# A hybrid mixer layer on eight cores: squares, trailing sums and head gates move from GpSimd to VectorE, the bias layout and one LayerNorm step to ScalarE

## Chip, cores and metric

The kernel runs on the 8 cores of one Trainium2 chip. The metric is the device time in microseconds of the slowest core. An engine is named as the profile names it: PE is TensorE's matmuls, DVE VectorE, ACT ScalarE, POOL GpSimd, SP SyncE, which issues most DMAs.

## What is computed

One layer with an RMSNorm, one input projection, three mixers whose outputs are gated and concatenated, one output projection, the residual and a last RMSNorm. x is 1024 x 2048, w_in 2048 x 5120, w_out 2048 x 2048, all float32. Cut to what matters:

```python
def _rmsnorm(x, g):
    y = x32 * lax.rsqrt(jnp.mean(x32 * x32, axis=-1, keepdims=True) + EPS)
    return (y * g).astype(x.dtype)

def _spatial_gating(u, v, ln_g, ln_b, w_s, b_s):          # mixer A
    u = jax.nn.gelu(u, approximate=False)
    v = _layernorm(jax.nn.gelu(v, approximate=False), ln_g, ln_b)
    mixed = jnp.einsum('gij,bnjgd->bnigd', w_s * mask[None], v) + b_s
    return u * mixed.reshape(B, S, A_WIDTH)

def _swa_sink_attention(q, k, v, sinks, rel_bias):        # mixer B, 16 q heads, 4 kv heads, window 128
    logits = jnp.einsum('bcqkgd,bcjkd->bckgqj', qb, kb) * (1.0 / math.sqrt(B_HEAD_DIM))
    logits = jnp.where(valid, logits + bias, -1e30)
    m = jnp.maximum(jnp.max(logits, axis=-1, keepdims=True), sink)
    p = jnp.exp(logits - m)
    p = p / (jnp.sum(p, axis=-1, keepdims=True) + jnp.exp(sink - m))
    return jnp.einsum('bckgqj,bcjkd->bcqkgd', p, vb)

def _multiscale_pool(xc, w_pool, scale):                  # mixer C, windows 2/4/8/16
    outs = [trailing_sum(xg[:, :, g], w) / cnt - xg[:, :, g] for g, w in enumerate(POOL_SIZES)]
    return jnp.einsum('bsgd,gde->bsge', pooled, w_pool) * scale

def reference(x, ...):
    h = _rmsnorm(x, norm_g)
    ua, va, ga, q, k, v, gb, xc, gc = jnp.split(h @ w_in, pts, axis=-1)
    mix = concat([ya * silu(ga), yb * silu(gb), yc * silu(gc)])
    return _rmsnorm(x + mix @ w_out, final_g)
```

## The kernel before

Each core computes 128 tokens and, with a halo of 64, needs 192. All weights go through every core: 56 steps of 1 MB (`STEPS`), 40 for the ten projections of 512 columns (kv, xc, q0, q1, va, ua, gb0, gb1, ga, gc; four row blocks each) and 16 for the output. To keep float32 precision a weight is split in two: ACT writes the rounded high half (`split_hi`, L413), DVE the rest (`split_lo`, L618), and PE multiplies high by high, high by low and low by high parts (L805 to L828). The raw weights have 6 slots, the halves 4. SP issues the load of step n once DVE has finished step n-6 (L265).

ACT and DVE run one loop over J from 0 to 55; in iteration J they do what the constants at the top put there (`AT_...`, `SCORES_AT` plus `TO_...`) and then the split of step J+3. PE runs step n and then the small matmuls with the same n. So an engine's order is written out by hand, and a small operation in iteration J stands ahead of the split of step J+3 on its engine.

What the change touches, by the lines of the kernel before:

- Squares of x for the token norm: ACT squares (L421), POOL adds them up in five operations (`sum_squares`, L310 to L312). Then POOL stores the small table of relative biases to HBM (L346), and SP, between the loads of steps 11 and 12, waits for that store and loads the bias tile from the table (L289). POOL adds the mask to it and copies it (L355, L356). The four softmax additions of DVE (`softmax_scores`, L648) read the tile backwards with a stride of 8 floats.
- The trailing sums of mixer C (`pool_rows_of_x`, L318 to L326): POOL multiplies by the token norm, adds four times with doubled shifts, scales, subtracts. They lie in the memory of later gates, so the SiLUs (L503) wait for a later POOL operation (`map_scaled`).
- LayerNorm of mixer A: POOL, three operations (L378 to L380). The products of the heads with their gates: POOL (L386). The broadcast of final_g: POOL (L390), after these. The products of y with final_g: POOL (L395).
- The output steps: for each quarter of the mixed rows o0, o1, o2 in turn, and o3 at the end. The quarters are turned by PE (`turn_mix`, L994) after steps 36, 37, 39 and 42; the turn after step 39 needs DVE's mix_a (L707, iteration 38), the one after step 42 its mix_c (L701).
- y0, y1 and y2 get x added by DVE (L719) when their steps are done, are squared by ACT (L520) and weighed by POOL; y3 ends the kernel with the root (L593), the scaling (L597, L774, L775) and four stores.

## Time and profile before

| what | us |
|---|---|
| device time, median of 3 runs (210.75 to 211.46) | 210.9 |
| the profiled execution, device time | 209.09 |
| its span on the slowest core (205.4 to 207.3 on the eight) | 207.3 |
| PE, DVE, ACT, POOL busy in that span | 192.1, 174.0, 152.8, 67.7 |
| mean rate of the DMAs over the span | 302 GB/s |

The page shows the slowest core of one profiled execution, here core 2; cores 2 and 4 have the same span. Busy time is a share of the whole span and hides that the kernel goes through stages; a stretch is read by what ends each engine's idle time. A busy PE is a modelled figure, as matmuls are pipelined. Where the timeline merges neighbouring instructions of one kind ("x3"), the time is that of all of them, and the shape that of the first.

### The profile page before, as it was taken

The page shows a single profiled execution, that of the slowest core. Times are in us where ns is not written, and L with a number is a line of the kernel's source. Part 1 is how long each engine was busy: PE and PEld are TensorE (multiplying, and loading weights), DVE is VectorE, ACT ScalarE, POOL GpSimd, SP SyncE. Part 2 cuts the span into 40 slices and gives each one's busy share as a digit, 9 for nine tenths or more (in the row PEclk, how much of TensorE's full clock was granted, in tenths as well). Part 3 has the DMA queues.
Part 4 walks back from the last instruction along what each step waited for, and adds up shares of the span by engine and source line. Part 5 has one row for each costly group of instructions (what it writes and reads, how often), then busy time and mean ns, then how long its engine had stood idle before and what let it go on. Part 6 is the DMA issues. An engine that isn't in the chain of part 4 may idle for free.

```text
span 207.3 us, 2767 instructions; the slowest of 8 cores (205.4 to 207.3 us)
## 1 busy us (share of the span) xinstructions
PE 192.1 (93%) x1038; PEld 160.0 (77%) x1038; DVE 174.0 (84%) x147; ACT 152.8 (74%) x185; POOL 67.7 (33%) x45
## 2 busy tenths in 40 slices
PE   8779988999998999999999999999989999999950
PEld 7779978998886777867777877877878788888830
DVE  0688899997589999679979988799999968799960
ACT  3769978657279685989798999956849585777750
POOL 1040399600429996003601000894065000000520
PEclk9999999999999999999999999999999999999997
DMA  6999999999999999999999999999999999996006
GB/s 105 294 316 335 317 353 342 347 276 248 304 334 326 360 337 357 340 346 346 334 334 340 351 310 305 334 319 340 340 343 346 316 324 352 343 329 227 16 0 202
DMA packets 13567, 62.64 MB, mean 302 GB/s; under 512 B 1729, under 2 KB 2033, under 8 KB 9073
## 3 DMA queue, kind: packets, MB, share of 16 engines
q1 hardware_dynamic: 13264, 62.40, 91.9%
q8 instruction: 8, 0.13, 0.2%
q10 hardware_dynamic: 194, 0.05, 0.1%
q14 instruction: 5, 0.04, 0.1%
q0 software_dynamic: 96, 0.02, 0.1%
HBM read 61.40 MB, written 1.06 MB: 301 GB/s over the span
## 4 chain that ended last, share of the span: by engine, by line
DMA 28%; DVE 27%; ACT 14%; PE 10%; issue 9%; POOL 6%; SPq 4%; ACTq 0%; POOLq 0%; DVEq 0%
DMA w_raw<-w_dram 24%; DVE w_lo L618 21%; ACT w_hi L413 8%; POOL x_square L310 4%; DMA rel_table<-table_sb 3%; PE rest L823 3%; PE rest L828 3%; PE rest L824 3%; SPq L265 2%; ACT logits L457 1%; DVE y L719 1%; POOL x_square L311 1%; DVE kv_t L639 1%; POOL x_square L312 1%; ACT rest L520 1%
## 5 line engine op out<-in xcount | busy, mean ns | idle before, releaser
L618 DVE TENSOR_TENSOR w_lo<-w_raw,w_hi 128x1024 fp32r<-128x1024 f32 (+2 forms) x81 | 143.9, 1812 | 20.6 <-ACT w_hi L413 20.5
L413 ACT ACTIVATE w_hi<-w_raw 128x1024 fp32r<-128x1024 f32 (+2 forms) x81 | 111.5, 1385 | 35.3 <-DMA w_raw<-w_dram 34.9
L823 PE MATMUL rest<-w_hi,x_split 128*128 128x512 f32 x128 | 51.9, 406 | 0.1
L824 PE MATMUL rest<-w_hi,x_split 128*128 128x512 f32 x128 | 50.1, 391 | 0.0
L828 PE MATMUL rest<-w_lo,x_split 128*128 128x512 f32 x128 | 36.4, 396 | 0.9 <-DVE w_lo L618 0.9
L828 PEld LDWEIGHTS rest<-w_lo,x_split 128*128 128x128 f32 x128 | 23.4, 188 | 8.1 <-DVE w_lo L618 3.4
L823 PEld LDWEIGHTS rest<-w_hi,x_split 128*128 128x128 f32 x128 | 24.0, 188 | 5.4 <-ACT w_hi L413 0.3
L824 PEld LDWEIGHTS rest<-w_hi,x_split 128*128 128x128 f32 x128 | 24.1, 188 | 4.5
L823 PE MATMUL quad<-w_hi,mix_hi 128*128 128x512 f32 x64 | 25.2, 394 | 0.0
L824 PE MATMUL quad<-w_hi,mix_lo 128*128 128x512 f32 x64 | 24.9, 390 | 0.0
L828 PE MATMUL quad<-w_lo,mix_hi 128*128 128x512 f32 x64 | 18.3, 389 | 0.0
L395 POOL TENSOR_TENSOR y<-y,final_g_sb 128x512 f32<-128x512 f32 x3 | 4.5, 1498 | 38.4 <-ACT rest L520 38.4
L805 PE MATMUL rest<-x_split,w_hi 128*128 128x384 f32 x64 | 14.6, 367 | 2.4 <-DVE x_split L610 1.3
L828 PEld LDWEIGHTS quad<-w_lo,mix_hi 128*128 128x128 f32 x64 | 12.0, 188 | 2.5
L805 PEld LDWEIGHTS rest<-x_split,w_hi 128*128 128x128 f32 x64 | 11.8, 206 | 2.8 <-DVE x_split L610 1.4
L824 PEld LDWEIGHTS quad<-w_hi,mix_lo 128*128 128x128 f32 x64 | 12.0, 188 | 2.4
L823 PEld LDWEIGHTS quad<-w_hi,mix_hi 128*128 128x128 f32 x64 | 12.0, 188 | 2.4
L610 DVE SCALAR_TENSOR_TENSOR x_split<-x_raw,consts_sb,x_split 128x192 fp32r<-128x192 f32 x16 | 7.9, 537 | 5.4 <-ACT x_split L403 5.4
L310 POOL TENSOR_TENSOR x_square<-x_square 128x768 f32<-128x768 f32 x3 | 8.2, 2743 | 10.4 <-issue 10.2
L805 PE MATMUL quad<-x_split,w_hi 128*128 128x288 f32 x64 | 10.3, 302 | 0.0
L812 PEld LDWEIGHTS rest<-x_split,w_lo 128*128 128x128 f32 x64 | 9.2, 206 | 0.5 <-DVE w_lo L618 0.4
L812 PE MATMUL rest<-x_split,w_lo 128*128 128x192 f32 x64 | 9.4, 286 | 0.0
(133 smaller groups left out, 198.2 us busy)
## 6 DMA issues: line engine op xcount, KB each, us to landing
w_raw<-w_dram SPq DMA_DIRECT2D x35, 1024.0 KB, 13.5
w_raw<-w_dram SPq DMA_DIRECT2D x38, 512.0 KB, 13.4
w_raw<-w_dram SPq DMA_DIRECT2D x8, 256.0 KB, 8.9
x_raw<-x_t_dram SPq DMA_DIRECT2D x3, 384.0 KB, 10.3
out_dram<-y SPq DMA_DIRECT2D x4, 256.0 KB, 3.6
bias<-rel_table SPq DMA_DIRECT2D x2, 256.0 KB, 7.9
maps_sb<-maps_dram SPq DMA_DIRECT2D x1, 512.0 KB, 14.4
x_raw<-x_t_dram SPq DMA_DIRECT2D x2, 192.0 KB, 4.4
```

The source lines that it names most:

```text
L265: sp.dma_start(w_raw[n % RAW_SLOTS][:, at], piece).then_inc(w_loaded[n % RAW_SLOTS][part], 16)
L310: settle(pool.tensor_tensor(x_square[:, 0:4, :], x_square[:, 0:4, :], x_square[:, 4 * c:4 * c + 4, :], ALU.add))
L311: settle(pool.tensor_tensor(x_square[:, 0:2, :], x_square[:, 0:2, :], x_square[:, 2:4, :], ALU.add))
L395: pool.tensor_tensor(y[:, c, :], y[:, c, :], final_g_sb[:, c, :], ALU.mult).then_inc(y_weighed, 1)
L413: sc.activation(w_hi[n % SPLIT_SLOTS][:, at], w_raw[n % RAW_SLOTS][:, at], ACT.Copy).then_inc(hi_done, 1)
L610: ve.scalar_tensor_tensor(out=x_split[:, k, 1, :], in0=x_raw[:, k, :], scalar=norm_g_sb[:, k:k + 1], in1=x_split[:, k, 0, :].bitcast(F32), ...
L618: ve.tensor_tensor(w_lo[n % SPLIT_SLOTS][:, at], w_raw[n % RAW_SLOTS][:, at], w_hi[n % SPLIT_SLOTS][:, at].bitcast(F32), ALU.subtract).the ...
L805: pe.matmul(banks[:, t, 0:2 * span], w_hi[n % SPLIT_SLOTS][:, at], x_split[:, kt, :, first_token:SPAN], start=kt == 0, stop=False)
L812: mm = pe.matmul(banks[:, t, 0:span], w_lo[n % SPLIT_SLOTS][:, at], x_split[:, kt, 0, first_token:SPAN], start=False, stop=kt == KT - 1)
L823: pe.matmul(bank, high(kt), hi, start=kt == 0 and not begun, stop=False)
L824: pe.matmul(bank, low(kt), hi, start=False, stop=False)
L828: mm = pe.matmul(bank, high(kt), w_lo[n % SPLIT_SLOTS][:, G * k:G * k + G], start=False, stop=kt == KT - 1)
```

## The change

The moves: the five additions of squares go from POOL to DVE, in iterations 1 to 3. The store of the table is POOL's first work after the constants, and the broadcast of the rows (L340) comes behind it and behind the split of step 2. SP loads the bias raw into the memory of the logits, and ACT lays it out, mask and order included, in iteration 13; DVE's additions then read it in order. The trailing sums go to DVE as seven parts at iterations 12 to 15. The first LayerNorm operation goes to ACT (iteration 32), the products of the heads to DVE (iterations 33 and 35). The turning of the probabilities, their copy and the value products come one iteration later, the swaps of sums at 27 and 33. The own tokens are turned together after step 10. The output runs o0 and o1 by quarter, then all of o2, then all of o3. The SiLUs and the map of mixer C wait for a semaphore of the trailing sums. Cut to its core:

```diff
 STEPS = tuple((g, c) for g in PROJECTIONS for c in range(4)) + tuple(
-    (g, c) for c in range(4) for g in ("o0", "o1", "o2")) + tuple(("o3", c) for c in range(4))
+    (g, c) for c in range(4) for g in ("o0", "o1")) + tuple((g, c) for g in ("o2", "o3") for c in range(4))
...
 SCORES_AT = (15, 18, 21, 24)
 
-TO_SOFTMAX, TO_EXP, TO_PROBS, TO_COPY, TO_VALUES = 1, 3, 5, 6, 8
+TO_SOFTMAX, TO_EXP, TO_PROBS, TO_COPY, TO_VALUES = 1, 3, 6, 7, 9
 TO_ATTENDED = TO_VALUES + 1
 AT_GELU = SCORES_AT[3] + TO_EXP + 1
 AT_LN = AT_GELU + 2
-AT_SWAP = (25, 30)
+AT_SWAP = (27, 33)
 AT_SGU = 36
 AT_SILU = (AT_LN + 1, AT_LN + 2, last_step("ga") + 1, last_step("gc") + 1)
 AT_MIX = (AT_SILU[2] + 2, AT_SILU[3] + 1)
+AT_MIX_B = (33, 35)
+AT_POOLED = (12, 12, 13, 13, 14, 14, 15)
 AT_POOL_MAP = 39
 AT_MIX_TURN = (36, 37, 39, 42)
 AT_BIAS, AT_MAPS, AT_OWN = 11, 22, 10
+AT_LAY = 13
 
 
...
-        bias = place("bias", [P, 2, P, HEADS // 2])
+        bias = place("bias", [P, 2, HEADS // 2, P])
...
+        bias_raw = place("bias_raw", [P, P, HEADS // 2], offset=at_logits)
...
                     sp.wait_ge(table_stored, 16 * 2)
                     for t in range(2):
-                        sp.dma_start(bias[CHUNK * t:CHUNK * t + CHUNK, 1, :, :].rearrange("p s m -> p (s m)"),
+                        sp.dma_start(bias_raw[CHUNK * t:CHUNK * t + CHUNK, :, :].rearrange("p s m -> p (s m)"),
...
-            def sum_squares():
-
-                for c in range(1, 4):
-                    pool.wait_ge(x_squared, c + 1)
-                    settle(pool.tensor_tensor(x_square[:, 0:4, :], x_square[:, 0:4, :], x_square[:, 4 * c:4 * c + 4, :], ALU.add))
-                settle(pool.tensor_tensor(x_square[:, 0:2, :], x_square[:, 0:2, :], x_square[:, 2:4, :], ALU.add))
-                pool.tensor_tensor(x_square[:, 0, :], x_square[:, 0, :], x_square[:, 1, :], ALU.add).then_inc(squares_summed, 1)
-
-            def pool_rows_of_x():
-
-                pool.wait_ge(xc_summed, 1)
-                pool.wait_ge(rstd_done, 2)
-                settle(pool.tensor_tensor(xc_t[:], xc_t[:], rstd_row[:, SPAN - XC:SPAN].unsqueeze(1).broadcast_to([P, 4, XC]), ALU.mult))
-                for g, (src, dst) in enumerate(((xc_t, pool_a), (pool_a, pool_b), (pool_b, pool_a), (pool_a, pool_b))):
-                    by = 2 ** g
-                    at = 2 * by - 1
-                    settle(pool.tensor_tensor(dst[:, g:4, at:XC], src[:, g:4, at:XC], src[:, g:4, at - by:XC - by], ALU.add))
-                for g, src in enumerate((pool_a, pool_b, pool_a, pool_b)):
-                    settle(pool.tensor_tensor(src[:, g, HIST:XC], src[:, g, HIST:XC], inv_sb[:, g, :], ALU.mult))
-                for g, src in enumerate((pool_a, pool_b)):
-                    settle(pool.tensor_tensor(xc_t[:, g::2, HIST:XC], src[:, g::2, HIST:XC], xc_t[:, g::2, HIST:XC], ALU.subtract))
-
...
-            all_rows = rows_sb[:].rearrange("p r d -> p (r d)")
-            pool.wait_ge(row_loaded, 16)
-            pool.partition_broadcast(all_rows, all_rows[0:1, :]).then_inc(broadcast_done, 1)
-            pool.wait_ge(broadcast_done, 1)
-
-            sum_squares()
             pool.wait_ge(table_copied, 1)
             for t in range(2):
                 pool.dma_start(table[t].rearrange("(i x) m -> x i m", i=2),
                                table_sb[:, :, HEADS // 2 * t:HEADS // 2 * t + HEADS // 2]).then_inc(table_stored, 16)
 
+            all_rows = rows_sb[:].rearrange("p r d -> p (r d)")
+            pool.wait_ge(row_loaded, 16)
+            pool.wait_ge(lo_done, split_count(2, 1))
+            pool.partition_broadcast(all_rows, all_rows[0:1, :]).then_inc(broadcast_done, 1)
+            pool.wait_ge(broadcast_done, 1)
+
             pool.wait_ge(consts_loaded, 16)
+            pool.wait_ge(bias_ready, 3)
             for m in range(2):
                 set_sinks(m)
...
             pool.wait_ge(sink_set, 2)
-            pool.wait_ge(bias_loaded, 16 * 2)
-            pool.tensor_scalar(bias[:, 0, CHUNK:P, :], bias[:, 1, CHUNK:P, :], mask_sb, None, ALU.add).then_inc(bias_ready, 1)
-            pool.tensor_copy(bias[:, 0, 0:CHUNK, :], bias[:, 1, 0:CHUNK, :]).then_inc(bias_ready, 1)
-            pool.wait_ge(bias_ready, 2)
-            pool_rows_of_x()
...
-            pool.wait_ge(ln_inv, 1)
-            settle(pool.tensor_scalar(va[:], va[:], rstd_ln[:], shift_ln[:], ALU.mult, ALU.add))
+            pool.wait_ge(ln_shifted, 1)
             settle(pool.tensor_tensor(va[:], va[:], ln_g_sb, ALU.mult))
             pool.tensor_tensor(va[:], va[:], ln_b_sb, ALU.add).then_inc(ln_done, 1)
             pool.wait_ge(ln_done, 1)
 
-            for half, i in enumerate(MIX_B):
-                pool.wait_ge(gated[i], 1)
-                pool.wait_ge(attended_done, half + 1)
-                pool.tensor_tensor(mix[i][:], mix[i][:], attended[:, half, :], ALU.mult).then_inc(mixed[i], 1)
-            for i in MIX_B:
-                pool.wait_ge(mixed[i], 1)
             pool.wait_ge(final_g_loaded, 16)
             pool.partition_broadcast(final_row, final_row[0:1, :]).then_inc(final_g_ready, 1)
             pool.wait_ge(final_g_ready, 1)
...
+            def lay_bias():
+
+                sc.wait_ge(bias_loaded, 16 * 2)
+                raw = bias_raw[:, ::-1, :].rearrange("p s m -> p m s")
+                sc.activation(bias[:, 0, :, 0:CHUNK], raw[:, :, 0:CHUNK], ACT.Identity, bias=mask_sb).then_inc(bias_ready, 1)
+                sc.activation(bias[:, 0, :, CHUNK:P], raw[:, :, CHUNK:P], ACT.Copy).then_inc(bias_ready, 1)
+                sc.activation(bias[:, 1, :, :], raw, ACT.Copy).then_inc(bias_ready, 1)
...
+            def layer_shift():
+                sc.wait_ge(ln_inv, 1)
+                sc.activation(va[:], va[:], ACT.Identity, bias=shift_ln[:], scale=rstd_ln[:]).then_inc(ln_shifted, 1)
...
-                    sc.wait_ge(map_scaled, 1)
+                    sc.wait_ge(pooled, 1)
...
+                if J == AT_LAY:
+                    lay_bias()
...
+                if J == AT_LN + 2:
+                    layer_shift()
...
+            def add_squares(c):
+
+                ve.wait_ge(x_squared, c + 1)
+                settle(ve.tensor_tensor(x_square[:, 0:4, :], x_square[:, 0:4, :], x_square[:, 4 * c:4 * c + 4, :], ALU.add))
+                if c == 3:
+                    settle(ve.tensor_tensor(x_square[:, 0:2, :], x_square[:, 0:2, :], x_square[:, 2:4, :], ALU.add))
+                    ve.tensor_tensor(x_square[:, 0, :], x_square[:, 0, :], x_square[:, 1, :], ALU.add).then_inc(squares_summed, 1)
...
-                    ve.wait_ge(bias_ready, 2)
+                    ve.wait_ge(bias_ready, 3)
...
-                                 bias[:, :, ::-1, 2 * m:2 * m + 2].rearrange("p c s a -> p a c s"), ALU.add
+                                 bias[:, :, 2 * m:2 * m + 2, :].rearrange("p c a s -> p a c s"), ALU.add
...
                 ve.tensor_tensor(xc_t[:], quad[:, :, 0:XC], kv_part[:, :, 0:XC], ALU.add).then_inc(xc_summed, 1)
+
+            def pool_rows_of_x(part):
+
+                if part == 0:
+                    ve.wait_ge(xc_summed, 1)
+                    ve.wait_ge(broadcast_done, 1)
+                    settle(ve.tensor_tensor(xc_t[:], xc_t[:], rows_of(XC), ALU.mult))
+                elif part < 5:
+                    src, dst = ((xc_t, pool_a), (pool_a, pool_b), (pool_b, pool_a), (pool_a, pool_b))[part - 1]
+                    g, by = part - 1, 2 ** (part - 1)
+                    at = 2 * by - 1
+                    settle(ve.tensor_tensor(dst[:, g:4, at:XC], src[:, g:4, at:XC], src[:, g:4, at - by:XC - by], ALU.add))
+                elif part == 5:
+                    for g, src in enumerate((pool_a, pool_b)):
+                        settle(ve.tensor_tensor(src[:, g::2, HIST:XC], src[:, g::2, HIST:XC], inv_sb[:, g::2, :], ALU.mult))
+                else:
+                    for g, src in enumerate((pool_a, pool_b)):
+                        last = ve.tensor_tensor(xc_t[:, g::2, HIST:XC], src[:, g::2, HIST:XC], xc_t[:, g::2, HIST:XC], ALU.subtract)
+                    last.then_inc(pooled, 1)
+
+            def mix_heads(i):
+
+                ve.wait_ge(gated[MIX_B[i]], 1)
+                ve.wait_ge(attended_done, i + 1)
+                ve.tensor_tensor(mix[MIX_B[i]][:], mix[MIX_B[i]][:], attended[:, i, :], ALU.mult).then_inc(mixed[MIX_B[i]], 1)
...
+                if J in (1, 2, 3):
+                    add_squares(J)
...
+                for part, at in enumerate(AT_POOLED):
+                    if J == at:
+                        pool_rows_of_x(part)
...
+                for i in range(2):
+                    if J == AT_MIX_B[i]:
+                        mix_heads(i)
...
+                pe.wait_ge(pooled, 1)
...
                 for c in range(3):
-                    if n == AT_OWN + c:
+                    if n == AT_OWN:
...
```

## Rows read from the trace of the kernel before

**Rows 1.** The page, part 1: busy us, share of the span, instructions.

```profile
PE 192.1 (93%) x1038; PEld 160.0 (77%) x1038; DVE 174.0 (84%) x147; ACT 152.8 (74%) x185; POOL 67.7 (33%) x45
```

**Rows 2.** Stretches of core 2 in us; last columns: granted clock, DMA share, GB/s.

```profile
...
41.00:44.00 3.00, 3.00 (x26) 3.00 (x26) 3.00 (x4) 1.60 (x3) 0.00 (x0) 1.00 1.02 272
44.00:47.00 3.00, 3.00 (x25) 2.92 (x25) 3.00 (x4) 1.66 (x2) 0.00 (x0) 1.00 0.89 291
47.00:50.00 3.00, 3.00 (x16) 2.57 (x15) 2.37 (x3) 2.54 (x3) 0.00 (x0) 1.00 1.04 242
50.00:53.00 3.00, 3.00 (x14) 2.44 (x13) 2.41 (x3) 1.64 (x4) 0.00 (x0) 1.00 0.97 270
...
56.00:110.00 54.00, 52.44 (x271) 40.21 (x270) 47.91 (x31) 44.28 (x60) 24.71 (x15) 1.00 1.00 341
110.00:131.00 21.00, 21.00 (x138) 16.59 (x137) 17.88 (x19) 19.95 (x26) 1.50 (x3) 1.00 1.00 325
131.00:154.00 23.00, 21.93 (x108) 17.80 (x107) 22.87 (x20) 15.48 (x12) 12.57 (x5) 1.00 1.01 336
...
```

**Rows 3.** ACT's high halves, core 2: one group by shape, one timeline row.

```profile
L413 ACT ACTIVATE w_hi<-w_raw 128x2048 fp32r<-128x2048 f32 x35 | 66.7, 1913 | 16.4 <-DMA w_raw<-w_dram 16.3
...
69.49 1.92 ACT L413 ACTIVATE w_hi<-w_raw 128x2048 fp32r<-128x2048 f32 x1 [1.67 <-DMA w_raw<-w_dram]
```

**Rows 4.** The chain that ended last, core 2: start us, us, what.

```profile
98.00 12.97 DMA w_raw<-w_dram
...
131.07 2.41 DVE w_lo L618
...
153.21 0.61 DVE mix_a L707
```

**Rows 5.** Core 2: the output steps as a stretch; the tail's timeline.

```profile
154.28:199.60 45.32, 44.97 (x203) 36.64 (x201) 39.72 (x28) 32.30 (x32) 7.14 (x3) 1.00 0.79 266
...
201.19 0.49 DVE L774 TENSOR_SCALAR y<-y,rstd_y 128x512 f32<-128x512 f32 x1 [0.21 <-POOL y L395]
```

**Rows 6.** SP, core 2: wait (us, times, longest); bias issue (timeline).

```profile
SPq L289 <- DMA rel_table<-table_sb: 5.6, 1, 5.6
...
43.69 1.15 SPq L289 DMA_DIRECT2D bias<-rel_table  x2
```

**Rows 7.** DVE, core 2: halves from 22 to 40 us (min/median/max); two groups.

```profile
L618 DVE TENSOR_TENSOR w_lo<-w_raw,w_hi x9: 1211/1617/2859, 24.0 to 39.3; 128x1024 fp32r<-128x1024 f32 x9
...
L648 DVE TENSOR_TENSOR logits<-quad,bias 128x512 f32<-128x512 f32 x4 | 4.5, 1133 | 0.0
...
L711 DVE TENSOR_TENSOR mix_lo<-rest,mix_hi 128x512 fp32r<-128x512 f32 x4 | 2.7, 676 | 0.0
```

**Rows 8.** DVE's timeline, core 2: start, us, instruction, [idle before, releaser].

```profile
24.01 17.62 DVE L618 TENSOR_TENSOR w_lo<-w_raw,w_hi 128x1024 fp32r<-128x1024 f32 x10 [0.91 <-ACT w_hi L413]
...
65.89 11.24 DVE L618 TENSOR_TENSOR w_lo<-w_raw,w_hi 128x1024 fp32r<-128x1024 f32 x6
...
89.33 2.29 DVE L618 TENSOR_TENSOR w_lo<-w_raw,w_hi 128x2048 fp32r<-128x2048 f32 x1 [3.02 <-ACT w_hi L413]
...
131.07 6.53 DVE L618 TENSOR_TENSOR w_lo<-w_raw,w_hi 128x2048 fp32r<-128x2048 f32 x2 [1.19 <-ACT w_hi L413]
...
138.79 7.79 DVE L618 TENSOR_TENSOR w_lo<-w_raw,w_hi 128x2048 fp32r<-128x2048 f32 x3
...
157.00 3.19 DVE L618 TENSOR_TENSOR w_lo<-w_raw,w_hi 128x2048 fp32r<-128x2048 f32 x1 [0.38 <-ACT w_hi L413]
```

**Rows 9.** POOL's timeline, core 2: LayerNorm, a head product, the broadcast.

```profile
130.85 1.29 POOL L379 TENSOR_TENSOR va<-va,rows_sb 128x512 f32<-128x512 f32 x1
...
139.01 3.21 POOL L386 TENSOR_TENSOR mix_b<-mix_b,attended 128x512 f32<-128x512 f32 x1 [0.25 <-DVE attended L668]
...
152.25 5.94 POOL L390 PARTITION_BROADCAST final_g_sb<-final_g_sb  x1 [10.02 <-issue]
```

**Rows 10.** PE's timeline, core 2: the transposes of mix_c.

```profile
163.04 0.66 PE L994 MATMUL rest<-ident,mix_c 128*128 128x128 f32 x4 [0.33 <-DVE mix_c L701]
```

4 lines of the change are left out of this document (2 added, 2 removed).

## The prediction

> **What bounds the kernel now.** I read the busy times first, then the stretches, then the chain that ended last, and only then single engines. All rows are of core 2, one of the two slowest. The busy times [rows 1] name no bound: PE 93%, DVE 84%, ACT 74%. The stretches [rows 2] do. From 56 to 110 us the 16 DMA engines have a share of 1.00 at 341 GB/s, and in the whole run 16.3 us of ACT's idle time before the full-size high halves ends with a landing weight [rows 3]: up to about 110 us the weight stream sets the pace, and what DVE, ACT or POOL do beside it is free as long as the raw slots are given back in time. The chain [rows 4] then changes hands: load of step 29 (98.0 to 111.0), ACT until the low half at 131.07 (ACT is busy 19.95 of the 21 us from 110 to 131, the exponentials, GELUs, SiLUs and table loads among the splits), DVE until 153.8 (22.87 of 23 us busy from 131 to 154), where mix_a, at 153.21 for 0.61 us, lets PE turn it and go on. From 154.28 to 199.60 PE is busy 44.97 of 45.32 us [rows 5]: the 16 output steps, 2.8 us each with what lies between them, run without a gap worth naming, while the stream needs 3.1 us for a step's 1 MB. PE started late and hardly idles again. After it stand 7.7 us of root, scaling and store. So the end is the sum of five pieces: the stream to step 29, ACT, DVE to mix_a, PE, the tail.
>
> **The change part by part.**
>
> The profiled execution took 209.09 us (span 207.3 and 1.8 around it); the median of the runs shown is 210.9, 1.8 above it. I work out a difference and put it on the median.
>
> *Table store first, bias load without a wait (stream).* Now POOL stores the table only behind its five adds of squares, so SP stands 5.6 us before the bias load and issues it at 43.69 with all later weights behind it [rows 6]. Afterwards the store follows the table copy at once and SP finds it done. What is that worth? Between 41 and 53 us the stream makes 272, 291, 242 and 270 GB/s against 341 [rows 2]: (69+50+99+71)/341 x 3 us = 2.5 us lost, the most that can come back. The least is the idle share alone, 0.11 x 3 = 0.3 us at 44 to 47, because elsewhere the engines were busy, only slower. The first two stretches (1.05 us) lie in the starved time; the last two hold the bias load itself, which stays the same transfer of 0.5 MB. I take 0.7, between the idle share and the starved stretches. The gain moves the landing of step 29, and everything behind it: **-0.7** (-2.5 to -0.3). The rows show the stretch of the bias load, whose descriptors start at steps of 32 bytes, at 242 GB/s with a share of 1.04, so the engines were slow on it rather than without work [rows 2]. The Trainium skill (DMA: Bandwidth & Descriptors, How a descriptor splits into AXI transactions) says that a descriptor off a 256-byte boundary costs only the unused bytes of its first piece; an estimate from that page is 6% at most for these of 4 KB. By that rule the load itself is not what is slow, the whole dip would belong to the starved queue, and the sum would be that of the first rival below.
>
> *Squares on DVE.* Three adds of 768, one of 384, one of 192 elements: at the shortest half's 1211 ns per 1024 elements [rows 7], 3.4 us before the splits of steps 4 to 6. Removed is what POOL's adds cost DVE: the ten halves from 24.01 took 17.62 us instead of 10 x 1.21 [rows 8], 5.5 us. The broadcast of the rows moves behind step 2 and may hold DVE for up to a broadcast's busy time. All of it is under the stream; without that cover it would be a gain of 2.1 us less that hold. 0.
>
> *Bias laid out by ACT, before its split of step 16.* 2048 elements per partition in three instructions: at least 1.91 us, one full split [rows 3]. At most that plus the strided price: VectorE's add with the strided bias takes 1133 ns, one of the same size without it 676 [rows 7], 0.46 us per 512 elements, so 3.7 us. The row speaks for the upper end, as this read has the same stride. Issued at 43.69 or sooner, the bias is there long before this place, and the split behind it, at 69.49, waits 1.67 us for its weight anyway [rows 3]; the rest comes out of ACT's later waits for the stream. 0; without that cover up to +2. In return four softmax adds lose 0.46 us each, where DVE waits for ACT (3.02 us at 89.33) [rows 8]: 0.
>
> *Trailing sums on DVE, iterations 12 to 15.* Nine instructions, 2998 elements at 2.29 us per 2048 (the split at 89.33, [rows 8]): 3.3 us, and 0.1 each, 4.2 us; all operands lie in SBUF, so if something held them they could cost twice that, but POOL has only two tiny copies then. Removed: the six splits from 65.89 took 11.24 us instead of 4 x 1.21 + 2 x 2.29 = 9.4 [rows 8], 1.8 us of holds (what POOL held before them is not counted). Net at most +2.4 us on DVE, with 3.02 us of waiting for ACT behind it. PE needs the sums only for the pooled map after step 39. 0; if DVE had no slack there, +2.4, and at the doubled price +6.6. The moved own-token transposes, later probability turns and earlier y0, y1 sums change order, not the number of instructions; the places they move past are under the stream or under PE. 0.
>
> *LayerNorm and the gates of the heads (the DVE piece, 131 to 154).* Here nothing hides. Holds first: POOL's second LayerNorm operation, its third, and the second product of the heads (first and last in [rows 9]) each hold one split: the two from 131.07 took 6.53 instead of 4.58 us, the three from 138.79 took 7.79 instead of 6.87 [rows 8], 2.9 us. Afterwards the first LayerNorm step is ACT's and POOL's two remaining operations come 0.9 us later, still in the middle of DVE's splits: two holds of about 1.0 stay, the third goes, -0.9. Added on DVE are the two products of the heads, 2 x 0.61 (as mix_a in [rows 4]): +1.2. ACT's extra operation, 0.7 us if it costs what DVE's of that size does [rows 7], sits before a split that DVE could not begin earlier because of the hold: 0. Then POOL's broadcast of final_g: it starts 10 us after POOL's last operation, at 152.25, and held the split at 157.00 (3.19 us instead of 2.29) [rows 8, 9]. It now starts near 148, ten after the add, and can hold a split ahead of mix_a: 0 to +0.9, and I take +0.4, since half of DVE's work there reads PSUM and none of it was held in the rows. PE's 0.33 us before the turn of mix_c [rows 10], behind this held split, goes. Sum **+0.4**: -0.9 + 1.2 + 0.4 - 0.3. Bounds: all holds gone, -2.9 + 1.2 - 0.3 = -2.0; both holds, the whole broadcast and ACT's 0.7 on the path, -0.9 + 1.2 + 0.9 + 0.7 = +1.9.
>
> *Output steps o0, o1 by quarter, then o2, o3.* PE does the same 16 steps and already works without a gap; the turns stay where they were in PE's order, so step 40 still waits for mix_a although its quarter is needed only at step 44. 0. In the tail y2 is now weighed earlier, and DVE's 0.21 us of waiting for POOL at 201.19 [rows 5] goes: **-0.15** (-0.2 to 0).
>
> Sum: -0.7 + 0.4 - 0.15 = -0.45 us. The profiled execution would be 208.6 and the median **210.5 us**, from 209.9 to 211.1 for this case.
>
> **The rivals.**
>
> *The stream gets the whole dip back.* The bias load is read while SP is never starved, the queue stays full and the slow packets hide: -2.5 + 0.4 - 0.15 = -2.25, 208.6 us. For it: all of 41 to 53 lies around the late bias load. Against: the engines had shares of 0.97 to 1.04 while they were slow, and the load is the same. The page on descriptors, in the Trainium skill, is the rule that speaks for it.
>
> *POOL's holds leave the DVE piece.* If the two operations fall into gaps or lose to DVE: -0.7 - 2.0 - 0.15 = -2.85, 208.0 us. For it: POOL's other product, between the two rows, met DVE's short reciprocals and held no split. Against: from 131 to 154 DVE is busy 22.87 of 23 us.
>
> *Slower: VectorE pays for what it was given in the one piece where it is the bound.* Products on DVE, both LayerNorm holds, ACT's operation and the broadcast before mix_a: +1.9, with only 0.3 back from the stream: +1.6, 212.5 us. It decides as soon as the time from step 34's split to mix_a grows by more than the stream returns. The Trainium skill (Perfetto Trace Analysis, Optimizing Scalar/DVE Operations) advises moving work off a saturated DVE, to ScalarE or even GpSimd; this change does the opposite.
>
> *The sums do not fit.* The seven parts at iterations 12 to 15 delay the splits until raw slots come back too late: +6.6 at the doubled price, less the 3.0 us of slack, less the 0.45: +3.15, 214.0 us. At the single price the slack holds them.
>
> **How the numbers follow.** About 0.3% (0.6 us) is what a measurement of this kernel can tell from no change. Forecast 0.38; whole dip back 0.17; holds gone 0.19; slower by the DVE piece 0.20; sums that do not fit 0.06. So faster 0.36, same 0.38, slower 0.26. The range reaches from the second rival to the third, 208.0 to 212.5; the last rival stays outside.
>
> **What would show it.** The stretch 41 to 53 us near 300 GB/s or more, and a load of step 29 that lands 0.7 us sooner: the stream term; at 341 the first rival. In the DVE rows two held splits and two products between step 34 and mix_a, and that stretch 0.4 us longer. PE without a gap for 45.3 us behind it. POOL idle from 37 to 110 us but for small copies; splits of steps 13 to 17 at their short time. I am wrong if PE has gaps after step 40, if ACT is late for the exponentials, or if the stream itself runs at another rate from 56 to 110 us.

## Result and profile after

The changed kernel takes 211.69 us (median of 17 runs) beside 210.65 us for the kernel before (17 runs): a ratio of 1.0055 with a 95% interval of 1.0032 to 1.0079, some 1.15 us slower. The forecast was 210.5, 0.45 us below the kernel before and too little to be told from no change. The time moved the other way; it lies inside the range, on the side of the third rival.

All rows of after are of core 2, as before. This execution took 213.85 us, the longest of the 17, and its slowest core is core 4 with a span of 212.0 us, so stretches are compared here, not totals. First the busy times, then the stretches (window, its length, the busy us of PE, PEld, DVE, ACT and POOL, then the last columns of [rows 2]):

```profile
PE 191.3 (91%) x1038; PEld 161.6 (77%) x1038; DVE 170.6 (81%) x163; ACT 156.2 (74%) x189; POOL 22.3 (11%) x24
```

```profile
41.00:44.00 3.00, 3.00 (x26) 3.00 (x25) 3.00 (x4) 1.83 (x2) 0.00 (x0) 1.00 1.01 314
44.00:47.00 3.00, 3.00 (x20) 2.65 (x19) 3.00 (x4) 1.66 (x3) 0.00 (x0) 1.00 1.04 318
47.00:50.00 3.00, 3.00 (x16) 2.54 (x15) 2.20 (x2) 1.72 (x3) 0.00 (x0) 1.00 0.99 224
50.00:53.00 3.00, 3.00 (x15) 2.49 (x14) 1.53 (x2) 2.04 (x4) 0.00 (x0) 1.00 0.96 265
56.00:110.00 54.00, 50.23 (x257) 40.45 (x256) 46.79 (x41) 47.46 (x63) 3.33 (x5) 0.97 1.00 332
...
132.26:156.97 24.71, 22.48 (x123) 17.50 (x121) 23.83 (x22) 15.91 (x13) 8.23 (x3) 1.00 1.00 331
157.44:202.22 44.78, 44.78 (x203) 36.73 (x200) 39.53 (x30) 31.81 (x32) 3.94 (x3) 1.00 0.76 252
```

POOL is relieved of two thirds of its work, and nothing is won by it. The two starved stretches recovered (272 and 291 to 314 and 318 GB/s), the two of the bias load did not (242 and 270; now 224 and 265). The DVE piece, from the end of step 34's high half to the end of mix_a, took 131.04 to 153.81 = 22.77 us before and takes 24.71 now. PE's output steps take 44.78 us without a gap instead of 45.32.

DVE's timeline in that piece, and POOL's:

```profile
132.29 2.29 DVE L605 TENSOR_TENSOR w_lo<-w_raw,w_hi 128x2048 fp32r<-128x2048 f32 x1 [1.67 <-ACT w_hi L384]
135.37 2.52 DVE L605 TENSOR_TENSOR w_lo<-w_raw,w_hi 128x2048 fp32r<-128x2048 f32 x1 [0.79 <-ACT w_hi L384]
137.82 1.79 DVE L715 TENSOR_TENSOR mix_b<-mix_b,attended 128x512 f32<-128x512 f32 x1
...
145.19 0.68 DVE L715 TENSOR_TENSOR mix_b<-mix_b,attended 128x512 f32<-128x512 f32 x1
...
148.59 3.94 DVE L605 TENSOR_TENSOR w_lo<-w_raw,w_hi 128x2048 fp32r<-128x2048 f32 x1
...
156.28 0.68 DVE L727 TENSOR_TENSOR mix_a<-mix_a,ua 128x512 f32<-128x512 f32 x1
```

```profile
135.82 3.23 POOL L357 TENSOR_TENSOR va<-va,rows_sb 128x512 f32<-128x512 f32 x1
148.22 2.30 POOL L361 PARTITION_BROADCAST final_g_sb<-final_g_sb  x1 [9.17 <-issue]
```

Step 39's low half takes 3.94 us instead of 2.29: POOL's broadcast of final_g lies beside it, ahead of mix_a ([rows 8, 9] had it at the split from 157.00, behind mix_a). The first product of the heads takes 1.79 instead of 0.68, beside POOL's LayerNorm, and DVE stands 0.79 us before step 35, whose high half now comes behind ACT's LayerNorm step.

The eight cores don't agree. From the traces, the end of step 34's high half to the end of mix_a, and the duration of step 39's low half, in us:

```
core                       0      1      2      3      4      5      6      7
before, piece          22.77  22.76  22.77  22.76  22.75  22.76  22.77  22.74
changed, piece         23.58  23.37  24.71  23.40  24.57  25.02  23.38  23.38
changed, low half 39    2.29   2.28   3.94   2.29   3.79   4.26   2.28   2.28
```

Five cores lose 0.6 to 0.8 us, three lose 1.8 to 2.3, and the time is that of the slowest core.

Core 4, the slowest here, lost still more behind mix_a. Two of its stretches, with the same columns:

```profile
155.00:158.00 3.00, 1.13 (x8) 0.97 (x8) 3.00 (x4) 0.00 (x0) 0.00 (x0) 1.00 0.95 279
158.50:161.50 3.00, 3.00 (x10) 2.42 (x9) 2.35 (x2) 2.40 (x3) 0.00 (x0) 0.50 1.01 289
```

PE, waiting for DVE, is busy 1.13 of 3 us; then the granted clock is 0.50, the lower of its two levels (1.2 GHz), and the 16 output steps take 46.17 us, 1.4 more than on core 2. Core 2 waited as long, and its clock stayed at 1.00.

The bias, ACT's three operations and the split behind them, then the first and last of the nine trailing sums and the split between:

```profile
67.36 1.28 ACT L408 ACTIVATE bias<-bias_raw,consts_sb 128x512 f32<-128x512 f32 x1
68.54 1.18 ACT L409 ACTIVATE bias<-bias_raw 128x512 f32<-128x512 f32 x1
69.63 2.12 ACT L410 ACTIVATE bias<-bias_raw 128x1024 f32<-128x1024 f32 x1
...
72.14 1.89 ACT L384 ACTIVATE w_hi<-w_raw 128x2048 fp32r<-128x2048 f32 x1
```

```profile
65.67 0.76 DVE L697 TENSOR_TENSOR xc_t<-xc_t,rstd_row 128x576 f32<-128x576 f32 x1
...
74.13 2.29 DVE L605 TENSOR_TENSOR w_lo<-w_raw,w_hi 128x2048 fp32r<-128x2048 f32 x1 [3.53 <-ACT w_hi L384]
...
80.13 0.42 DVE L708 TENSOR_TENSOR xc_t<-pool_b,xc_t 128x256 f32<-128x256 f32 x1
```

Step 16's high half starts at 72.14 instead of 69.49 [rows 3]; by step 20 the difference is gone (82.07 before, 81.96 after). In between DVE waits 3.53 us for that split, so the sums cost it nothing there.

### The profile page after: what moved, and what is told of

The parts are those of the page before. It is cut to its first block, busy times and chain, and to the rows that moved or that the text cites. A ratio compares the mean times of both kernels' runs of the same rounds, so it can differ in the third digit from the quotient of the medians.

```text
span 212.0 us, 2769 instructions; the slowest of 8 cores (206.6 to 212.0 us)
## 1 busy us (share of the span) xinstructions
PE 193.9 (91%) x1038; PEld 163.9 (77%) x1038; DVE 169.8 (80%) x163; ACT 155.6 (73%) x189; POOL 23.5 (11%) x24
## 3 DMA queue, kind: packets, MB, share of 16 engines
HBM read 61.40 MB, written 1.06 MB: 295 GB/s over the span
## 4 chain that ended last, share of the span: by engine, by line
DMA 32%; PE 22%; DVE 19%; ACT 13%; issue 6%; SPq 5%; ACTq 0%; DVEq 0%
DMA w_raw<-w_dram 32%; DVE w_lo L605 14%; PE quad L851 7%; PE quad L852 7%; PE quad L856 7%; ACT w_hi L384 7%; SPq L269 3%; DVE mix_b L715 1%; SPq L263 1%; ACT logits L436 1%; PE rest L1023 1%; ACT L482 1%; ACT L463 1%; ACT bias L408 1%; ACT bias L409 1%
## 5 line engine op out<-in xcount | busy, mean ns | idle before, releaser
L605 DVE TENSOR_TENSOR w_lo<-w_raw,w_hi 128x1024 fp32r<-128x1024 f32 (+2 forms) x81 | 134.7, 1692 | 27.5 <-ACT w_hi L384 27.2
L384 ACT ACTIVATE w_hi<-w_raw 128x1024 fp32r<-128x1024 f32 (+2 forms) x81 | 109.8, 1382 | 26.6 <-DMA w_raw<-w_dram 25.6
L851 PE MATMUL rest<-w_hi,x_split 128*128 128x512 f32 x128 | 52.3, 408 | 0.0
L852 PE MATMUL rest<-w_hi,x_split 128*128 128x512 f32 x128 | 50.9, 398 | 0.0
L856 PEld LDWEIGHTS rest<-w_lo,x_split 128*128 128x128 f32 x128 | 24.4, 192 | 6.8 <-DVE w_lo L605 1.5
L851 PEld LDWEIGHTS rest<-w_hi,x_split 128*128 128x128 f32 x128 | 24.6, 192 | 5.4 <-issue 0.2
L852 PEld LDWEIGHTS rest<-w_hi,x_split 128*128 128x128 f32 x128 | 24.6, 192 | 4.8
L851 PE MATMUL quad<-w_hi,mix_hi 128*128 128x512 f32 x64 | 26.1, 408 | 0.0
L852 PE MATMUL quad<-w_hi,mix_lo 128*128 128x512 f32 x64 | 25.6, 401 | 0.0
L490 ACT ACTIVATE mix_hi<-rest 128x512 fp32r<-128x512 f32 x4 | 2.4, 599 | 11.9 <-PE rest L1023 11.9
L366 POOL TENSOR_TENSOR y<-y,final_g_sb 128x512 f32<-128x512 f32 x3 | 5.6, 1861 | 46.3 <-ACT rest L503 46.3
L597 DVE SCALAR_TENSOR_TENSOR x_split<-x_raw,consts_sb,x_split 128x192 fp32r<-128x192 f32 x16 | 6.0, 415 | 4.2 <-ACT x_split L374 4.2
```

What stands on the lines that cost most here:

```text
L366: pool.tensor_tensor(y[:, c, :], y[:, c, :], final_g_sb[:, c, :], ALU.mult).then_inc(y_weighed, 1)
L384: sc.activation(w_hi[n % SPLIT_SLOTS][:, at], w_raw[n % RAW_SLOTS][:, at], ACT.Copy).then_inc(hi_done, 1)
L490: sc.activation(mix_hi[:, 4 * i:4 * i + 4, :].rearrange("p t s -> p (t s)"), side[i % 2], ACT.Copy).then_inc(mix_hi_done, 1)
L597: ve.scalar_tensor_tensor(out=x_split[:, k, 1, :], in0=x_raw[:, k, :], scalar=norm_g_sb[:, k:k + 1], in1=x_split[:, k, 0, :].bitcast(F32), ...
L605: ve.tensor_tensor(w_lo[n % SPLIT_SLOTS][:, at], w_raw[n % RAW_SLOTS][:, at], w_hi[n % SPLIT_SLOTS][:, at].bitcast(F32), ALU.subtract).the ...
L851: pe.matmul(bank, high(kt), hi, start=kt == 0 and not begun, stop=False)
```

## Experiments

The late broadcast and the products, the bias and the sums on POOL again ran on one chip, the others on another; the kernel before takes 213.0 us on both (medians of 212.9 to 213.3), and every ratio is to it on the same chip.

**The changed kernel and the kernel before again.** No edit.

> The changed kernel unaltered, beside the other three, for a second profile and a ratio on their chip. If the later landing of step 29 (1.2 us in the median over the cores) belongs to the change, it is seen against the kernel before's own order of loads on this chip too (step 29's high half 1 us later than with the table alone stored first); if it is the spread of the stream between executions, it is within 0.5 us of that. Broadcast of final_g: it starts some ten us after POOL's last LayerNorm operation, so where it meets a split ahead of mix_a the stretch from step 34's high half to mix_a is 24.5 us, elsewhere 23.4. Ratio to the kernel before 1.003 to 1.008.

> The kernel before, unaltered, for a profile on the chip of the other three and as a measure of what the comparison can tell. Its ratio lies within 0.998 to 1.002. If the later landing of step 29 belongs to the change, the high half of step 29 starts 1 us sooner here than in the changed kernel with the LayerNorm step later, whose stream is that of the change; if it is the spread of the stream, within 0.5 us.

Measured: 1.0054 (1.0025 to 1.0084) and 1.0008 (0.9974 to 1.0041). Step 29's high half starts at 113.09 and 113.11 us, medians over the cores: no difference in the stream to step 29 is to be seen. The 1.2 us of the first pair of profiles (111.00 to 112.22 on core 2) did not return. One profile tells such a thing to some 0.75 us: of the last experiments, whose edits lie behind step 29, the kernel before with two of them starts it at 112.36, the changed kernel with two or three at 113.10 and 113.11. Two cores of the repeated changed kernel, by the timelines of DVE and POOL, first core 2, then core 0:

```profile
149.14 2.30 POOL L361 PARTITION_BROADCAST final_g_sb<-final_g_sb  x1 [9.40 <-issue]
149.49 3.96 DVE L605 TENSOR_TENSOR w_lo<-w_raw,w_hi 128x2048 fp32r<-128x2048 f32 x1
```

```profile
149.79 2.28 DVE L605 TENSOR_TENSOR w_lo<-w_raw,w_hi 128x2048 fp32r<-128x2048 f32 x1
150.06 4.18 POOL L361 PARTITION_BROADCAST final_g_sb<-final_g_sb  x1 [9.81 <-issue]
...
153.63 2.62 DVE L605 TENSOR_TENSOR w_lo<-w_raw,w_hi 128x2048 fp32r<-128x2048 f32 x1
```

On core 2 the broadcast starts 0.35 us ahead of the split, takes 2.30 us, and the split takes 3.96. On core 0 it starts 0.27 us behind it, the split keeps its 2.28 and the broadcast takes 4.18. Whoever starts first makes the other wait, and the start hangs on POOL's idle time ahead of its broadcast, 9.27 to 10.98 us over the cores. Here the broadcast is first on cores 2 and 6 (pieces of 24.92 and 24.80 us, 23.4 to 23.5 on the others); core 6 is the slowest (212.2 us), and there the granted clock fell to 0.50 behind PE's wait as on core 4 above (16 steps of 45.76 us). The Trainium skill (SBUF — State Buffer, Who interferes with whom) says that a DVE instruction with two SBUF inputs contends with a GpSimd instruction that reads SBUF, and that the order of issue decides who blocks. These rows agree with both.

**Broadcast late.** POOL waits for mix_a before it:

```diff
+            pool.wait_ge(mixed[MIX_A], 1)
             pool.wait_ge(final_g_loaded, 16)
             pool.partition_broadcast(final_row, final_row[0:1, :])
```

> The changed kernel, with POOL's broadcast of final_g held until mix_a is made. Theory (the DVE piece pays): in the changed kernel the low half of step 39 takes 3.94 us instead of 2.29 because the broadcast runs beside it, and mix_a, and PE behind it, wait for DVE. So mix_a and PE's step 40 come 1.65 us sooner and the time is 1.5 us below that of the changed kernel, some 0.4 us below the kernel before. Rival (DVE is late for other reasons, and the hold sits in slack): step 39 takes 2.3 us, but mix_a comes less than 0.5 us sooner and the time stays 0.6 us or more above the kernel before.

Measured: 1.0011 (0.9982 to 1.0040), where the changed kernel has 1.0055. Timeline of DVE and POOL, core 2:

```profile
150.93 2.28 DVE L606 TENSOR_TENSOR w_lo<-w_raw,w_hi 128x2048 fp32r<-128x2048 f32 x1
...
156.96 0.69 DVE L728 TENSOR_TENSOR mix_a<-mix_a,ua 128x512 f32<-128x512 f32 x1
...
157.86 4.16 POOL L362 PARTITION_BROADCAST final_g_sb<-final_g_sb  x1 [16.47 <-issue]
...
160.84 5.39 DVE L606 TENSOR_TENSOR w_lo<-w_raw,w_hi 128x2048 fp32r<-128x2048 f32 x2 [0.38 <-ACT w_hi L385]
```

The piece is 23.02 to 23.06 us on all eight cores, 0.3 us more than before. The hold is gone, as the theory has it, but the time is only 0.9 us below the changed kernel's, not 1.5, and not below the kernel before. The intervals overlap a little; two kernels below that keep the hold have 1.0048 and 1.0064 on the same chip. What is gained comes from the held cores: on the others the piece is 0.3 us shorter, but PE's 16 steps, with the broadcast beside them again, take 45.30 us instead of 44.77.

**Head products on POOL again**, so the broadcast behind them as well.

```diff
-                for i in range(2):
-                    if J == AT_MIX_B[i]:
-                        mix_heads(i)
+            for half, i in enumerate(MIX_B):
...
+                pool.tensor_tensor(mix[i][:], mix[i][:], attended[:, half, :], ALU.mult).then_inc(mixed[i], 1)
```

> The changed kernel, with the two products of the heads on POOL again, where they stood, and so the broadcast behind them. Theory (the DVE piece pays for products and broadcast): DVE loses 1.79 and 0.68 us of products, gets back one held split of about 1.0, and the broadcast falls behind mix_a (-1.65): -2.5 + 1.0 - 1.65 = about -3 us from the end of step 34's high half to mix_a, the time 1.5 to 3 us below the changed kernel. If the broadcast alone matters, this gives no more than the kernel with the held broadcast (-1.5). Rival (POOL is now late with the second product and PE's turn of the quarter b1 waits for it): PE has a gap before that turn and the time is within 0.6 us of the changed kernel.

Measured: 1.0022 (0.9989 to 1.0055), the piece 22.95 us. No more than the late broadcast alone: what the products cost DVE comes back as holds, as the rows of the splits of steps 35 and 36 and of steps 37 and 38 show (5.82 and 5.57 us instead of 4.57):

```profile
137.35 5.82 DVE L611 TENSOR_TENSOR w_lo<-w_raw,w_hi 128x2048 fp32r<-128x2048 f32 x2 [0.79 <-ACT w_hi L390]
...
144.36 5.57 DVE L611 TENSOR_TENSOR w_lo<-w_raw,w_hi 128x2048 fp32r<-128x2048 f32 x2
```

**ACT's LayerNorm step one iteration later.**

```diff
-                if J == AT_LN + 2:
+                if J == AT_LN + 3:
                     layer_shift()
```

> The changed kernel, with ACT's LayerNorm step one iteration later, behind the high half of step 35, and nothing else changed. Theory (ACT's step delays the one split for which DVE now waits): DVE's wait of 0.79 us ahead of the low half of step 35 goes, the stretch from step 34's high half to mix_a falls from 23.4 us (24.5 where the broadcast meets it) by 0.6 to 0.8, the time by 0.3%. Rival (POOL's two operations, now 2 us later, each hold another split by 1 us): the stretch stays within 0.3 us.

No ratio came out of its runs; the trace decides. DVE's timeline, then POOL's, core 0:

```profile
134.30 4.67 DVE L605 TENSOR_TENSOR w_lo<-w_raw,w_hi 128x2048 fp32r<-128x2048 f32 x2 [1.67 <-ACT w_hi L384]
...
138.88 1.79 DVE L715 TENSOR_TENSOR mix_b<-mix_b,attended 128x512 f32<-128x512 f32 x1
140.59 3.38 DVE L605 TENSOR_TENSOR w_lo<-w_raw,w_hi 128x2048 fp32r<-128x2048 f32 x1
```

```profile
137.43 2.69 POOL L356 TENSOR_TENSOR va<-va,rows_sb 128x512 f32<-128x512 f32 x1 [21.92 <-ACT va L471]
...
140.20 1.63 POOL L357 TENSOR_TENSOR va<-va,rows_sb 128x512 f32<-128x512 f32 x1
```

The wait of 0.79 us ahead of step 35 is gone and step 36 is held by 1.1 us instead: the rival. The piece is 23.54 us, no shorter than 23.38.

**Bias on POOL again, sums on POOL again.** One part of the change undone in each, the plus lines standing in POOL's program:

```diff
-                if J == AT_LAY:
-                    lay_bias()
+            pool.tensor_scalar(bias[:, 0, CHUNK:P, :], bias[:, 1, CHUNK:P, :], mask_sb, None, ALU.add).then_inc(bias_ready, 1)
+            pool.tensor_copy(bias[:, 0, 0:CHUNK, :], bias[:, 1, 0:CHUNK, :]).then_inc(bias_ready, 1)
...
-                for part, at in enumerate(AT_POOLED):
-                    if J == at:
-                        pool_rows_of_x(part)
+            pool_rows_of_x()
```

> The changed kernel, with the bias laid out by POOL again and read with a stride by the softmax adds; the table is still stored first. Theory (the 4.6 us of the three instructions on ACT came out of the stream): the high half of step 16 starts 2.5 us sooner, the loads of steps 22 to 25 are issued 1.8 to 3 us sooner, step 34's high half ends 1.0 to 1.2 us sooner, and the time falls by about 1.0 us against the changed kernel. Rival (ACT's lateness is made up by step 21, as the records of the high halves show, and the later part of the stream has other reasons): step 34's high half ends within 0.3 us of the changed kernel's, and with 4 x 0.46 us more on DVE for the strided reads the time is equal or up to 0.5 us longer.

> The changed kernel, with the trailing sums on POOL again. Theory (they are free where they stand): DVE loses 4.6 us of sums at 66 to 78 us but waits for the high half of step 16 there anyway, some splits are held by POOL again (1.8 us), and step 34's split, mix_a and the time stay within 0.6 us of the changed kernel. Rival (the sums make the low halves of steps 16 to 20 late, and with them the raw slots and the stream): the loads of steps 22 to 25 are issued 1 us or more sooner, step 34's high half ends 0.5 to 1.2 us sooner, and the time falls by as much.

Measured: 1.0048 (1.0017 to 1.0079) and 1.0064 (1.0027 to 1.0100), both the changed kernel's ratio; the piece is 23.38 us (medians) in both. Both parts are free where they stand, as far as these ratios tell, though the bias took ACT 4.58 us.

**Table stored first, alone in the kernel before.** The store and its wait moved ahead of the broadcast of the rows.

```diff
+            pool.wait_ge(table_copied, 1)
+            for t in range(2):
+                pool.dma_start(table[t].rearrange("(i x) m -> x i m", i=2),
+                               table_sb[:, :, HEADS // 2 * t:HEADS // 2 * t + HEADS // 2]).then_inc(table_stored, 16)
             all_rows = rows_sb[:].rearrange("p r d -> p (r d)")
...
             sum_squares()
```

> The kernel before, with the table stored ahead of the broadcast and the squares, and nothing else changed. The prediction's term: SP no longer stands before the bias load, the starved part of the dip returns, step 29 lands 0.7 us sooner and the time falls by 0.7 (2.5 if the whole dip from 41 to 53 us goes). Rival (the dip is the bias load's own, wherever it is issued): the bias load is issued 10 us sooner, waits in the queue, the rate at 47 to 52 us is still 240 to 300 GB/s, and the time is within 0.4 us of the kernel before.

Measured: 1.033 (1.027 to 1.039). No test of the stream: the wait for the table copy now stands ahead of POOL's other work. Its timeline, core 2:

```profile
21.68 1.62 POOL L340 DMA_DIRECT2D rel_table<-table_sb  x2 [19.78 <-ACT table_sb L431]
36.28 2.52 POOL L345 PARTITION_BROADCAST rows_sb<-rows_sb  x1 [12.98 <-issue]
55.09 5.55 POOL L310 TENSOR_TENSOR x_square<-x_square 128x768 f32<-128x768 f32 x3 [16.29 <-issue]
```

The squares come at 55 us and step 12's high half at 62.9 instead of 55.3 (medians over the cores). With the broadcast and the squares behind it on POOL, the early store costs more than it brings: these moves of the change belong together. This kernel shows the hold too, without the change's other moves: on three of its cores the broadcast of final_g starts ahead of the split of step 40, which takes 3.60 to 3.77 us there, and the piece is 24.1 to 24.2 us instead of 22.7 to 22.8 on the other five; PE's 16 steps behind it take 44.7 to 44.8 us instead of 45.3.

**Bias from another source; by one load; on ACT's queue.** Three kernels, each the changed one with another load: the first plus line is the other source, the second the one load, the last two are ACT issuing the two old loads.

```diff
-    bass.AP(table.tensor, REL * (HEADS // 2) * t, [[HEADS // 2, CHUNK], [1, P * HEADS // 2]])
+    w[t, 0:CHUNK * P * HEADS // 2].rearrange("(p d) -> p d", p=CHUNK)
+    bass.AP(table.tensor, 0, [[REL * (HEADS // 2), 2], [HEADS // 2, CHUNK], [1, P * HEADS // 2]])
+                if J == 4:
+                    load_bias()
```

> The changed kernel, with the two loads of 256 KB read from rows of the weights that follow one another in memory (4 KB for each partition) and not from the stored table, whose 4 KB pieces start 32 bytes apart; the bias is therefore not the right one. Theory (the source's overlapping pieces make the dip): from 45 to 55 us the rate is 320 GB/s or more instead of 257 and 293, step 29 lands 1 to 2 us sooner, and the time falls by as much, unless a later stage takes it. Rival (something else at that time, such as the load's two queues or the switch of sources, makes the dip): the rate stays under 300 and the time within 0.4 us of the changed kernel.

> The changed kernel, with the bias read from the same table by one load of 512 KB over 128 partitions, and not by two of 256 KB over 64 partitions each. Theory (a load over half of the partitions runs at part of the rate, wherever it is issued): the rate from 48 to 52 us, 223 and 234 GB/s in the changed kernel, goes to 320 or more, step 29 lands about 1 us sooner, and the time falls by about 1 us against the changed kernel, to within 0.3% of the kernel before. Rival (the overlapping source, whose other pattern gave 0.5% back, makes the dip): the rate from 48 to 52 stays under 270 and the time within 0.3% of the changed kernel's ratio of 1.0055.

> The changed kernel, with the two bias loads, unaltered in form, issued by ACT on its own queue at iteration 4, beside the weights and not among them. Theory (a load over 64 partitions is slow by itself, and holds the weights only while it stands ahead of them in one queue): the rate stays at 300 or more throughout 36 to 56 us, the dip to 223 and 234 GB/s at 48 to 52 us is gone, step 29 lands 1 to 1.5 us sooner, and the time falls by 0.5%, to the kernel before or under it. Rival (the same bytes cost the engines the same time on any queue): the dip only moves to the time of the load, step 29 lands within 0.4 us, and the time stays.

Measured: 1.0007 (0.9961 to 1.0054), 1.0562 (1.0502 to 1.0621) and 1.0001 (0.9943 to 1.0059). The stretches of core 2, with the columns as above, first the kernel before on this chip, then the changed kernel, the other source, ACT's queue:

```profile
38.00:44.00 6.00, 6.00 (x51) 6.00 (x51) 6.00 (x7) 4.05 (x5) 1.31 (x2) 1.00 1.01 320
...
48.00:52.00 4.00, 4.00 (x23) 3.45 (x23) 2.53 (x3) 2.90 (x4) 0.00 (x0) 1.00 0.90 231
```

```profile
38.00:44.00 6.00, 5.80 (x47) 5.80 (x48) 6.00 (x7) 3.65 (x5) 0.00 (x0) 1.00 0.98 326
...
48.00:52.00 4.00, 4.00 (x21) 3.39 (x20) 1.52 (x3) 1.65 (x3) 0.00 (x0) 1.00 0.96 212
...
54.00:60.00 6.00, 4.28 (x26) 3.73 (x26) 4.24 (x7) 3.18 (x3) 0.00 (x0) 1.00 1.00 323
```

```profile
48.00:52.00 4.00, 4.00 (x21) 3.39 (x20) 2.97 (x3) 2.47 (x3) 0.00 (x0) 1.00 1.03 245
...
54.00:60.00 6.00, 5.36 (x31) 4.33 (x30) 4.67 (x7) 3.87 (x4) 0.00 (x0) 1.00 1.03 390
```

```profile
38.00:44.00 6.00, 6.00 (x52) 6.00 (x50) 5.93 (x5) 2.33 (x3) 1.13 (x1) 1.00 1.00 281
...
48.00:52.00 4.00, 4.00 (x19) 3.28 (x18) 2.68 (x3) 3.21 (x4) 0.00 (x0) 1.00 0.98 289
```

The dip at 48 to 52 us is there with the late and the early issue. The early bias load (34.37 instead of 44.80) only waits longer in the queue, 17.9 us to landing instead of 8.0, so that it lands near 52 us either way:

```profile
bias_raw<-rel_table SPq DMA_DIRECT2D x2, 256.0 KB, 17.9
```

The other source leaves most of the dip. Step 29 starts at 112.14 us, 0.95 sooner, which is little more than one profile can tell, and the time, with the broadcast hold on four cores, can't be told from the changed kernel's. On ACT's queue part of the dip moves to the time of the load, and step 29 starts at 113.12, as in the changed kernel; its time can't be told from either. The one load is a failure: no weight of step 12 lands for 17 us, as ACT's timeline shows. Its source has an outermost level of 2 that the two loads have not; whether that is the cause stays open, since the trace does not tell the packets of one DMA engine from those of another.

```profile
69.63 1.06 ACT L383 ACTIVATE w_hi<-w_raw 128x1024 fp32r<-128x1024 f32 x1 [16.81 <-DMA w_raw<-w_dram]
```

**The DVE piece cleared.** The broadcast held until step 45 is split, ACT's LayerNorm step one iteration later, mix_a one iteration later and its turn behind step 41; then without the LayerNorm step; then the two edits in the kernel before; then with the bias on ACT's queue.

```diff
+            pool.wait_ge(lo_done, split_count(45, 0))
-AT_MIX = (AT_SILU[2] + 2, AT_SILU[3] + 1)
+AT_MIX = (AT_SILU[2] + 3, AT_SILU[3] + 1)
-AT_MIX_TURN = (36, 37, 39, 42)
+AT_MIX_TURN = (36, 37, 41, 42)
```

> The changed kernel, with the DVE piece cleared in three ways: the broadcast of final_g held until step 45 is split, ACT's LayerNorm step one iteration later (behind the high half of step 35, not ahead of it), and mix_a made one iteration later with its turn behind step 41, since its quarter is first needed at step 44. Theory (the DVE piece sets when PE starts): DVE's wait of 0.79 us for step 35's high half goes, PE starts step 40 behind its low half and not behind mix_a (-1.1), and the stretch from step 34's high half to PE's step 40 falls from 23.9 us or more to about 22; the time falls by 2 us against the changed kernel and by about 1 us against the kernel before. Rival (the stream takes over): PE starts sooner but then waits for landing weights in steps 44 to 52, the stretch of PE grows from 44.8 to 46 us, and the time ends within 0.5 us of the kernel before.

> The changed kernel with two of the three edits of the cleared one: the broadcast of final_g held until step 45 is split, and mix_a one iteration later with its turn behind step 41; ACT's LayerNorm step stays where the change put it. Theory (ACT's step only trades DVE's wait of 0.79 us for a hold of 1.1 us on the low half of step 36): the stretch from step 34's high half to PE's step 40 is as short as in the cleared kernel, 22.0 us, or 0.3 us shorter, and the ratio 0.991 to 0.996. Rival (the later LayerNorm step was a third of the gain): the stretch is 0.6 to 0.8 us longer and the ratio 0.997 or above.

> The kernel before with the same two edits and nothing of the change: the broadcast held until step 45 is split, and mix_a one iteration later with its turn behind step 41. Theory (the two edits carry the gain, the change's own moves are worth nothing): PE's step 40 starts 1 us sooner after step 34's high half than in the kernel before (23.2 us there), the held split of step 41 and PE's 0.33 us go, and the ratio is 0.991 to 0.996, as in the changed kernel with these edits. Rival (the moves were worth something, hidden by the broadcast): the ratio is 0.3% or more above that of the changed kernel with the edits.

> The changed kernel with the two edits (broadcast late, mix_a's turn later) and the bias loads on ACT's queue. If the two gains are serial pieces: the ratio of the two edits less 0.3 to 0.5%, 0.987 to 0.991. If the dip only moves: as the two edits alone, 0.991 to 0.996.

Measured, with medians over the cores from the traces (us; step 34's high half to PE's step 40, then PE's 16 steps):

```
                                  to step 40   16 steps   ratio (95%)
before (again)                         23.22      45.30   1.0008 (0.9974 to 1.0041)
changed (again)                        23.85      44.77   1.0054 (1.0025 to 1.0084)
cleared, three edits                   21.98      45.50   0.9937 (0.9900 to 0.9975)
cleared, two edits                     21.81      45.55   0.9926 (0.9891 to 0.9961)
the two edits in the kernel before     21.95      45.91   0.9980 (0.9951 to 1.0010)
two edits, bias on ACT's queue         21.79      45.67   0.9932 (0.9903 to 0.9961)
```

What goes is PE's wait at the turn of mix_a. PE's timeline, core 2, the changed kernel again; then the first output matmul of the two edits, which follows the pooled map at once:

```profile
155.23 1.13 PE L1011 MATMUL rest<-maps_sb,xc_t 128*128 128x128 f32 x8
157.94 0.66 PE L1023 MATMUL rest<-ident,mix_a 128*128 128x128 f32 x4 [1.58 <-DVE mix_a L727]
```

```profile
154.99 1.06 PE L1012 MATMUL rest<-maps_sb,xc_t 128*128 128x128 f32 x8
155.80 0.48 PE L852 MATMUL quad<-w_hi,mix_hi 128*128 128x512 f32 x1
```

PE's start hung on the DVE piece. mix_a comes no sooner in these kernels (it is in fact made later), but PE no longer waits for it: step 40 starts 2.0 us sooner, and on core 0 of the changed kernel again that is the wait of 1.38 us and the turn's own 0.66. The turn now lies among the 16 steps, which take 0.8 us longer. That leaves 1.3 us on a core without the hold and some 1.5 more on one with it, and the changed kernel is 1.3% faster (1.0054 to 0.9926), 0.7% faster than the kernel before. The waits that the rival expected stand on single cores only: with the two edits three of the eight take 46.1 to 48.9 us for the 16 steps. The LayerNorm step had no part in the gain. The same two edits in the kernel before give 0.2%, not to be told from none. The changed kernel's moves may thus be worth 0.5% once the two waits are out of the way; the intervals overlap (up to 0.9961 and down to 0.9951), the stretches of the table account for 0.1 and 0.4 us of it, and the rest was not found. The bias on ACT's queue adds nothing.

The cleared kernel was also run with the one bias load.

> The kernel with the DVE piece cleared (broadcast late, ACT's LayerNorm step and mix_a's turn later) and the bias read in one load over 128 partitions. If stream and DVE piece are two serial pieces: 0.6% below the kernel before by the one, 0.4% by the other, ratio 0.989 to 0.991. If the stream already bounds the cleared kernel's output steps too, the one load helps there as well: 0.988 or lower. If PE's output steps wait for nothing but their own time, the gain of the one load is only what step 29 lands sooner.

Measured: 1.0467 (1.0412 to 1.0521), with step 12's high half at 69.1 us. The load's delay swallows everything; it says nothing on the two gains.

## Why the prediction was wrong, step by step

**What bounds the kernel: right.** Stream to step 29, then ACT, then DVE, then PE. From the start of step 29's high half to the end of step 34's it is 20.04 us in the kernel before and 20.05 in the changed one (medians), and the loss arose in the DVE piece behind it.

**Stream, -0.7: measured 0, to within some 0.75.** Without this term the forecast has no gain, so its failure took the sign away. The two starved stretches did recover, by 42 and 27 GB/s, but step 29 starts at 113.09 beside 113.11 us. The load of the bias is slow in every place tried (212 to 245 GB/s in SP's queue, 281 on ACT's), and the early issue only lengthens its time in the queue. My reading of 0.7 counted rates, not the landing; where the regained bytes went is not shown. The sign of being wrong that I had named, another rate from 56 to 110 us, stands in the first pair (332 GB/s instead of 341) and not in the second (333 and 335 on core 2). The first rival falls with the term: most of the dip is not the starved queue's. The rule on descriptors that spoke for that rival (the Trainium skill, DMA: Bandwidth & Descriptors, How a descriptor splits into AXI transactions) is not refuted: with a source whose pieces follow one another at 4 KB the stretch from 48 to 52 us still makes 245 GB/s, so the offset of 32 bytes makes at most a small part of that dip. What was wrong is my step from "the offset is cheap" to "so the load is not slow".

**DVE piece, +0.4, which is +0.7 up to mix_a and -0.3 in PE: up to mix_a measured +0.6 on most cores and +1.8 to 2.3 on three.** The step that failed is the broadcast's hold, sized at +0.4 and at most +0.9. The terms:
- The broadcast, 0 to +0.9, taken at +0.4. It holds step 39 by 3.96 - 2.28 = 1.68 us where it starts first, and step 40 by 0.34 (2.62 us) where it starts second. The bound was too low: 0.9 is what the split at 157.00 lost [rows 8] to a broadcast that had begun long before it [rows 9]; a split that starts just behind one lost 1.5 to 2.0 (3.79 to 4.26 us).
- Holds, -0.9. The two LayerNorm operations cost 0.25 (step 35) and 1.1 us (the first product) where 2.9 were lost before: -1.55, better than forecast.
- The products, +1.2: 0.68 us each, starting 0.08 before the last one ends: right.
- ACT's LayerNorm step, forecast 0 because a hold covered it. The hold went, and the cover with it: 0.79 us of waiting. Moving it later only brings the hold back.

Where the broadcast starts second that is -1.55 + 1.2 + 0.79 + 0.34 = +0.8, against 0.62 measured. That this is near the forecast +0.7 is luck: the holds came out 0.65 better and ACT's step 0.79 worse. On the three cores it is 1.2 to 1.6 more, and holding the broadcast back takes that away.

**PE's 0.33 us before mix_c: right**, and the 16 steps shrink by 0.5 (45.30 to 44.77), since no broadcast holds a split beside them; with the broadcast late they take 45.30 again. So a core without the hold loses 0.62 - 0.53 = 0.1 us and a core with it 1.3 to 1.7. To some of these comes the lower clock behind PE's wait, 1.0 and 1.4 us on the slowest cores of the two profiles of the changed kernel; the forecast had no term for it. In the seven profiles with this hold, two of the changed kernel and five of kernels that keep it, the drop stands on 6 of 19 held cores and on none of the 37 others; why not on all 19 is open. The measured 1.15 us, of the slowest core of each execution, lies between.

**Bias on ACT, 0: right, its price too low.** 4.58 us, not at most 3.7. ACT's waits for the stream still covered it, as the kernel with the bias on POOL shows.

**Squares on DVE, 0: right.** They take 5.6 us with the hold that was allowed for, under the stream.

**Sums on DVE, 0: right.** Nine operations between 65.67 and 80.55, 4.56 us for 4.2 forecast; with the sums on POOL the time is the same.

**Output order, 0, and tail, -0.15.** The wait [rows 5] is gone; the tail is 7.74 us instead of 7.68, so the term did not show.

**The rivals.** "Slower by the DVE piece" had the mechanism and its place; its +1.9 counted the broadcast at 0.9 on every core, where it is 1.2 to 1.6 on two or three of the eight, and nothing back from PE, where 0.5 came; its 0.7 for ACT's step came as 0.79. "POOL's holds leave" and "the sums do not fit" did not come. The rule beside the slower rival (the Trainium skill, Perfetto Trace Analysis, Optimizing Scalar/DVE Operations) is weaker than I put it: offloading a saturated DVE to ScalarE or even GPSIMD may make sense, but GPSIMD and DVE share an SBUF read port, so moving work between those two might not help. The products agree with that: on POOL again they gave 1.0022, on DVE with the late broadcast 1.0011.

## What to carry to other kernels

When work leaves an engine, follow what stood behind it: POOL's broadcast moved up with the emptied queue and landed ahead of the one operation that PE waits for. The time that DVE lost beside POOL did not go when the products moved from one to the other; it showed up as a hold on the next operation, so ask what lies beside POOL's work, not how much of it there is. A turn that is issued earlier than its quarter is needed is a wait that can be moved before any work is. And where the time is that of the slowest of eight cores, a hold that strikes some of them in each execution is priced at its full size, not at half.

## What the runs showed of the hardware

- A partition broadcast of POOL and a split of DVE hold each other by who starts first: a start 0.35 us ahead of the split or 0.27 behind it decided 1.7 us on DVE, and it differs from core to core in one execution.
- Behind a wait of PE on some held cores the granted clock was 0.50 (1.2 GHz) for 3 to 4 us, and the 16 output steps took 1.0 to 1.5 us longer; on other cores the same wait left it at 1.00.
- POOL idles for 9.27 to 10.98 us ahead of the broadcast of final_g, and in the kernel with the store first for 12.98 us ahead of one and 16.29 us behind it, with nothing in the profile that it waits for. When it must wait for mix_a for that long anyway, it starts 0.2 us behind mix_a's end.
- ACT reads 1024 elements at a stride in 2.12 us, where a split half of 1024 takes 1.06.
- While two loads of 256 KB over 64 partitions each stand in the queue of the weights, the stream makes 212 to 245 GB/s for 4 us; the same bytes as one load, with one more level in its source, made the kernel 5.6% longer.
